# An encoder layer on eight cores: first tiles split whole, value copies on ScalarE, finer pieces around the two residual sums

**Profile.** The page is one execution under the profiler, slowest core; times in us unless marked ns, Lnnn a source line. Parts: engine busy times, 40 slices in busy tenths (PEclk is TensorE's granted clock), DMA queues, the critical chain, the costliest instruction groups (busy, mean ns, idle before and its releaser), DMA issues.

```text
span 266.5 us, 3606 instructions; the slowest of 8 cores (262.1 to 266.5 us)
## 1 busy us (share of the span) xinstructions
PE 254.6 (96%) x1256; PEld 204.7 (77%) x1256; DVE 214.3 (80%) x274; ACT 186.9 (70%) x283; POOL 43.8 (16%) x44
## 2 busy tenths in 40 slices
PE   7699999999899999999999999999999999999990
PEld 6588897766577788789787678888887878888790
DVE  1399537889999867484789897989898999997974
ACT  4298339779479535354678698888879878876772
POOL 1010059304035000001030047030503000000000
PEclk9979999999999999999999999999999999999998
DMA  6899999897496207566269909999999999999302
GB/s 138 237 326 314 274 314 299 270 279 272 144 286 261 92 2 210 203 226 250 79 202 298 364 22 315 304 338 343 317 344 330 325 333 334 338 332 319 132 4 79
DMA packets 20050, 65.60 MB, mean 246 GB/s; under 512 B 2368, under 2 KB 3264, under 8 KB 20032
## 3 DMA queue, kind: packets, MB, share of 16 engines
q1 hardware_dynamic: 18416, 61.69, 70.6%
q10 hardware_dynamic: 1296, 3.02, 3.9%
q0 software_dynamic: 320, 0.66, 1.0%
HBM read 64.31 MB, written 0.53 MB: 243 GB/s over the span
## 4 chain that ended last, share of the span: by engine, by line
PE 68%; issue 13%; DMA 6%; POOL 5%; DVE 5%; SPq 1%; ACT 1%; DVEq 0%; POOLq 0%
PE ps L1173 17%; PE ps L1175 17%; PE ps L1179 17%; PE ps L1309 4%; DMA xt<-in_x_t 3%; PE ps L1410 3%; PE ps L1454 3%; PE ps L1420 3%; DMA lb_kept<-lb_small 2%; DVE low L880 1%; PE ps L1348 1%; PE ps L1436 1%; PE ps L1390 1%; DVE k_t L948 1%; POOL rstd_lat L547 1%
## 5 line engine op out<-in xcount | busy, mean ns | idle before, releaser
L880 DVE TENSOR_TENSOR low<-raw,high 128x1024 fp32r<-128x1024 f32 (+2 forms) x108 | 130.8, 1244 | 18.0 <-ACT high L624 17.7
L624 ACT ACTIVATE high<-raw 128x1024 fp32r<-128x1024 f32 (+2 forms) x108 | 110.7, 1046 | 25.8 <-PE ps L1179 20.9
L1173 PE MATMUL ps<-high,hh 128*128 128x512 f32 (+2 forms) x116 | 49.2, 424 | 2.7 <-DVE hl L905 2.4
L1175 PE MATMUL ps<-low,hh 128*128 128x512 f32 (+2 forms) x116 | 43.5, 375 | 0.0
L1179 PE MATMUL ps<-high,hl 128*128 128x512 f32 (+2 forms) x116 | 43.4, 375 | 0.0
L1173 PEld LDWEIGHTS ps<-high,hh 128*128 128x128 f32 x116 | 22.3, 192 | 9.6 <-issue 4.0
L1175 PEld LDWEIGHTS ps<-low,hh 128*128 128x128 f32 x116 | 22.4, 193 | 4.5 <-issue 1.6
L1173 PE MATMUL ps<-high,u_high 128*128 128x512 f32 x64 | 25.4, 398 | 0.0
L1175 PE MATMUL ps<-low,u_high 128*128 128x512 f32 x64 | 25.4, 397 | 0.0
L1179 PEld LDWEIGHTS ps<-high,hl 128*128 128x128 f32 x116 | 22.2, 191 | 4.2
L1179 PE MATMUL ps<-high,u_low 128*128 128x512 f32 x64 | 25.2, 394 | 0.0
(11 more groups left out here) (222 smaller groups left out, 416.5 us busy)
## 6 DMA issues: line engine op xcount, KB each, us to landing
raw<-in_w_stream SPq DMA_DIRECT2D x105, 512.0 KB, 9.3
xt<-in_x_t SPq DMA_DIRECT2D x7, 256.0 KB, 10.6
gains<-in_gain_rows ACTq DMA_DIRECT2D x3, 512.0 KB, 7.0
raw<-in_w_stream SPq DMA_DIRECT2D x3, 416.0 KB, 10.6
w_q<-in_w_uq SPq DMA_DIRECT2D x1, 768.0 KB, 14.6
raw<-in_w_stream SPq DMA_DIRECT2D x2, 256.0 KB, 7.2
lb<-lb_kept POOLq DMA_DIRECT2D x1, 512.0 KB, 10.1
w_kv<-in_w_ukv SPq DMA_DIRECT2D x1, 512.0 KB, 15.6
```

Source lines behind the costliest of these rows:

```text
L624: act.activation(parts_of(n)[0][:, cols], raw[slot][:, cols], ACT.Copy).then_inc(high_made, 1)
L880: dve.tensor_tensor(low_part[:, cols], raw[raw_slot(n)[0]][:, cols], high_part[:, cols].bitcast(F32), ALU.subtract).then_inc(low_made, 1)
L1173: pe.matmul(out, act_high, w_high[:, cols], start=start, stop=False)
L1175: pe.matmul(out, act_high, w_low[:, cols], start=False, stop=False)
```

**Starting point.**

| | before |
|---|---|
| median of 3 runs | 266.46 us (266.2 to 268.97) |
| profiled execution, its own time | 268.53 us |
| its span, slowest core | 266.5 us (cores 262.1 to 266.5) |
| TensorE matmul busy | 254.6 us, 96% |
| VectorE busy | 214.3 us, 80% |
| ScalarE busy | 186.9 us, 70% |
| GpSimd busy | 43.8 us, 16% |
| DMA | 65.60 MB, mean 246 GB/s |

**Reference program.**

```python
def trunk(x, p, lbs, ...):                       # 1 layer, d 1024, two groups of 512 tokens
    h = rmsnorm(x, norm_mix_pre)
    cq, ckv, kr, hq, hff, hfb, hi, hg = split(h @ w_in)
    a = rmsnorm(mla(cq, ckv, kr, q_norm, w_uq, kv_norm, w_ukv, cos, sin), att_out_norm)
    r = hgrn2(hq, hff, hfb, hi, hg, lbs[0], lbs[1], hg_out_norm)
    mix = concatenate([a, r]) @ w_o
    x = x + rmsnorm(mix, norm_mix_post)          # x1 in the kernel
    h = rmsnorm(x, norm_mlp_pre)
    m = square(relu(h @ w_up)) @ w_down          # 4096 wide
    x = x + rmsnorm(m, norm_mlp_post)            # x2 in the kernel
    e = p @ w_ple
    x = x + rmsnorm(e * sigmoid(x @ w_ple_gate), norm_ple)
    return x

def mla(cq, ckv, kr, ...):                       # 8 heads, 96 wide, values 64 wide
    kv = (rmsnorm(ckv, kv_norm) @ w_ukv)         # k_nope and v: the "projections"
    ...                                          # rope, softmax, times v

def hgrn2(...): ...                              # gated linear recurrence, both directions
```

**Change tried.** The two first tiles are loaded by one transfer each and split by one operation on each engine, both ahead of the second block of x. ScalarE instead of VectorE copies the four value projections out of PSUM. x1 and x2 are made in five pieces (128, 128, 256, 256, 256 columns) in other PSUM banks; turning and splitting them alternates with the first three "up" tiles, and with the last "ple" and first "gate" tile. GpSimd instead of VectorE adds epsilon for x1's norm, and the second half of the gain multiplication of x1 comes after the first three pieces.

```diff
-HALVED = 2
-PIECES = 4
-PIECE = D // PIECES
-X1_BANKS = (0, 2, 1, 3)
-X2_BANKS = (0, 1, 4, 5)
+X_PIECES = [(0, 1), (1, 1), (2, 2), (4, 2), (6, 2)]
+PIECES = len(X_PIECES)
+X1_BANKS = (0, 6, 2, 1, 3)
+X2_BANKS = (0, 3, 1, 4, 5)
...
-    s += [("xs", 0), ("half", 0), ("half", 1)]
+    s.append(("xs", 0))
     split(0)
+    split(1)
     s += [("xs", 1), ("x_sq", 0), ("bounds",)]
-    split(1)
     both(0)
...
-    s += [("mix_sq", 1), ("mix_root",), ("mix_fill",), ("high", up + 2), ("mix_gain", 1)] + [("x1", i) for i in range(PIECES)]
-    s += [("x1_turn", i) for i in range(PIECES)]
-    s += [("x1_high", 0), ("x1_high", 1), ("x1_low", 0), ("low", up + 2), ("x1_low", 1)]
-    s += [("x1_high", 2), ("x1_high", 3), ("x1_low", 2), ("x1_low", 3)]
+    s += [("high", up + 2), ("mix_sq", 1), ("low", up + 2), ("mix_root",), ("mix_fill",)]
+    s += [("x1", 0), ("x1_turn", 0), ("x1_high", 0), ("x1", 1), ("x1_turn", 1), ("x1_high", 1), ("x1", 2)]
+    s += [("x1_low", 0), ("mix_gain", 1), ("x1_low", 1), ("x1", 3), ("x1", 4)]
+    s += [("high", up + 3), ("use", up, None), ("x1_turn", 2), ("x1_high", 2), ("x1_low", 2), ("low", up + 3)]
+    s += [("high", up + 4), ("x1_high", 3), ("use", up + 1, None), ("x1_turn", 3), ("x1_turn", 4), ("low", up + 4)]
+    s += [("x1_low", 3), ("x1_high", 4), ("high", up + 5), ("use", up + 2, None), ("low", up + 5), ("x1_low", 4)]
+    s += [("x1_sq",), ("x1_root",)]
...
-    s += [("use", TILES.index(("ple", j)), None) for j in range(2)]
-    s += [("mlp_sq", 1), ("mlp_root",), ("mlp_gain", 1), ("high", FIRST["gate"] + 2)]
-    s += [("x2", i) for i in range(PIECES)]
-    for i in range(PIECES):
-        s += [("x2_turn", i), ("x2_high", i), ("x2_low", i)]
-        if i == 2:
-            s += [("low", FIRST["gate"] + 2)]
+    ple, gate = FIRST["ple"], FIRST["gate"]
+    second = TILES.index(("ple", 1))
+    s += [("use", ple, None), ("use", second, (None, 0)), ("mlp_sq", 1), ("mlp_root",), ("mlp_gain", 1), ("high", gate + 3)]
+    s += [("x2", 0), ("x2_turn", 0), ("x2_high", 0), ("x2", 1), ("use", second, (None, 1)), ("x2_turn", 1), ("x2_high", 1)]
+    s += [("x2", 2), ("x2_low", 0), ("x2", 3), ("x2_low", 1), ("x2", 4), ("use", gate, (None, 0)), ("x2_turn", 2)]
+    s += [("x2_high", 2), ("x2_low", 2), ("low", gate + 3), ("use", gate, (None, 1))]
+    s += [("x2_turn", 3), ("x2_high", 3), ("x2_low", 3), ("x2_turn", 4), ("x2_high", 4), ("x2_low", 4)]
...
-            sp.dma_start(raw[0][:, 0:LAT + Q_LORA], w_stream[0, :, 0:LAT + Q_LORA]).then_inc(half_loaded[0], 16)
-            sp.dma_start(raw[1][:, 0:BANK], w_stream[STREAM_AT["f"], :, 0:BANK]).then_inc(half_loaded[1], 16)
             load(0)
+            load(1)
             for k in range(1, KD):
                 sp.dma_start(xt[:, k, :], x_t[k * P:(k + 1) * P, :]).then_inc(x_loaded[k], 16)
-                load(k)
+                if k > 1:
+                    load(k)
...
                 elif kind == "mix_root":
+                    pool.wait_ge(mix_squared, 2)
+                    pool.tensor_scalar(small["ssq_n"][:, 0:1], small["ssq_n"][:, 0:1], small["ssq_n"][:, 1:2], EPS, ALU.add,
+                                       ALU.add).then_inc(mix_eps, 1)
...
-                elif kind == "half":
-                    n, = args
-                    act.wait_ge(half_loaded[n], 16)
-                    cols = slice(0, tile_width(TILES[n][0]) // 2)
-                    act.activation(high[n][:, cols], raw[n][:, cols], ACT.Copy).then_inc(half_high, 1)
...
+                    elif what == "v":
+                        act.activation(v_att[:, m, :], ps[:, bank, :], ACT.Copy).then_inc(proj_act, 1)
...
-                    if what == "k":
-                        dve.tensor_copy(k_t[0:NOPE, 2 * m + 1, :], ps[NOPE:2 * NOPE, bank, :]).then_inc(proj_dve, 1)
-                    else:
-                        dve.tensor_copy(v_att[:, m, :], ps[:, bank, :]).then_inc(proj_dve, 1)
+                    dve.tensor_copy(k_t[0:NOPE, 2 * m + 1, :], ps[NOPE:2 * NOPE, bank, :]).then_inc(proj_dve, 1)
...
             def use(n, part):
                 kind, j = TILES[n]
-                if n >= HALVED or part[1]:
+                if n or part[1]:
                     pe.wait_ge(low_made, n + 1)
-                elif n:
-                    pe.wait_ge(half_low, 2)
                 else:
-                    pe.wait_ge(half_high, 1)
+                    pe.wait_ge(high_made, 1)
```

More of the change, by code:

```diff
@@ L167 @@
     low.q1 proj_act.5 high.q3 proj_dve.5 proj.6 use.q1 proj_act.6 high.hg0 proj.7 low.q2 decay.2 proj.8 proj_act.7
[L168 to L186, removed]
-"""
+    decay.4 high.hg1 use.q2 proj_act.8 proj.9 high.hg2 low.q3 proj.10 proj_act.9 use.q3 low.hg0 proj.11
@@ new lines @@
+    proj_act.10 q_sig high.hg3 use.hg0 masks job.0 low.hg1 proj_act.11 high.v0 use.hg1 q_mul low.hg2 xq.0 high.v1
+    job.1 use.hg2 job.2 low.hg3 xq.2 high.v2 decay.3 xq.1 use.hg3 score.0 low.v0 hg_sig high.v3 score.1 value.1.0
+    low.v1 ln.2 ln.1 value.1.1 low.v2 ln.3 value.1.2 max.0 exp.0 value.1.3 low.v3 max.1 exp.1 hg_mul value.1.4
+    log.2 value.1.5 value.1.6 value.1.7 p_turn.0 log.1 p_copy.0 first.0 value.2.0 p_turn.1 p_copy.1 first.1
+    value_read.1 mix_keys.1 value.2.1 pv.0 score.2 k_sum max.2 exp.2 value.2.2 pv.1 score.3 level.0 max.3 exp.3
@@ new lines @@
+    grow_keys.0 mix_keys.2 value.2.3 p_turn.2 level.1 pick.0 p_copy.2 value.2.4 p_turn.3 grow.0 p_copy.3 value.2.5
+    log.3 pv.2 score.4 max.4 exp.4 late_loads grow_keys.1 mix_keys.3 value.2.6 pv.3 score.5 level.2 pick.1 max.5
+    exp.5 grow.1 value.2.7 job.3 value_read.2 job_exp.3 p_turn.4 p_copy.4 own_load value.3.0 p_turn.5 p_copy.5
+    kd.3 grow_keys.2 mix_keys.4 level.3 pick.2 job.4 job_exp.4 grow.2 value.3.1 pv.4 score.6 max.6 exp.6 kd.4
+    value.3.2 pv.5 score.7 max.7 exp.7 grow_keys.3 mix_keys.5 level.4 pick.3 job.5 job_exp.5 grow.3 value.3.3
@@ new lines @@
+    p_turn.6 p_copy.6 kd.5 value.3.4 p_turn.7 p_copy.7 grow_keys.4 mix_keys.6 level.5 pick.4 value.3.5 grow.4 pv.6
+    value.3.6 pv.7 grow_keys.5 mix_keys.7 level.6 pick.5 value.3.7 grow.5 att_mul att_sq att_root value_read.3
+    value.0.0 level.7 att_scale value.0.1 state.0 high.wo0 pick.6 value.0.2 state.1 low.wo0 grow.6 s_copy a_turn.0
+    value.0.3 high.wo1 s_add a_high.0 low.wo1 a_low.0 pick.7 value.0.4 value.0.5 high.wo2 low.wo2 value.0.6
+    value.0.7 value_read.0 high.wo3 use.wo0 low.wo3 o.0 o.1 high.wo4 low.wo4 o_sq.0 o_root.0 use.wo1 o_sq.1
@@ L190, in schedule, with piece_of, piece_columns @@
+    o_root.1 high.wo5 o_gate.0 o_gate.1 use.wo2 o_scale.0 o_scale.1 a_turn.1 a_turn.2 low.wo5 a_high.1 a_low.1
+    a_high.2 use.wo3 a_low.2 high.wo6 use.wo4 low.wo6 high.wo7 use.wo5 low.wo7 high.up0 mix_sq.0 use.wo6 low.up0
+    mix_gain.0 high.up1 use.wo7 low.up1
+"""
+def piece_of(k):
+    return sum(first <= k for first, _ in X_PIECES) - 1
+def piece_columns(i):
+    first, count = X_PIECES[i]
+    return slice(first * P, (first + count) * P)
 def schedule():
@@ L248, in schedule @@
     up = FIRST["up"]
-    s += [("mix_sq", 1), ("mix_root",), ("mix_fill",), ("high", up + 2), ("mix_gain", 1)] + [("x1", i) for i in range(PIECES)]
-    s += [("x1_turn", i) for i in range(PIECES)]
-    s += [("x1_high", 0), ("x1_high", 1), ("x1_low", 0), ("low", up + 2), ("x1_low", 1)]
-    s += [("x1_high", 2), ("x1_high", 3), ("x1_low", 2), ("x1_low", 3)]
+    s += [("high", up + 2), ("mix_sq", 1), ("low", up + 2), ("mix_root",), ("mix_fill",)]
[5 more added lines that the diff above has]
+    s += [("x1_sq",), ("x1_root",)]
     for g in range(4):
         for k in range(KD):
-            use("up", KD * g + k)
-            if (g, k) == (0, 2):
-                s += [("x1_sq",), ("x1_root",)]
+            if g or k > 2:
+                use("up", KD * g + k)
             if (g, k) == (2, 0):
@@ L264, in schedule @@
     for j in range(32):
-        use("down", j, ahead=j < 31)
+        use("down", j)
         if j in (2, 4):
@@ L269, in schedule @@
             s += [("mlp_sq", 0), ("mlp_gain", 0)]
-    s += [("use", TILES.index(("ple", j)), None) for j in range(2)]
-    s += [("mlp_sq", 1), ("mlp_root",), ("mlp_gain", 1), ("high", FIRST["gate"] + 2)]
-    s += [("x2", i) for i in range(PIECES)]
-    for i in range(PIECES):
-        s += [("x2_turn", i), ("x2_high", i), ("x2_low", i)]
-        if i == 2:
-            s += [("low", FIRST["gate"] + 2)]
+    ple, gate = FIRST["ple"], FIRST["gate"]
[5 more added lines that the diff above has]
+    s += [("x2_turn", 3), ("x2_high", 3), ("x2_low", 3), ("x2_turn", 4), ("x2_high", 4), ("x2_low", 4)]
     s += [("ple_copy", 0), ("ple_copy", 1)]
     for j in range(8):
-        use("gate", j)
+        if j:
+            use("gate", j)
         if j == 4:
@@ L423, in trunk_kernel @@
         x_loaded = [sem(f"x_loaded{k}") for k in range(KD)]
-        half_loaded = [sem(f"half_loaded{n}") for n in range(HALVED)]
-        half_high, half_low, turns_loaded = (sem(n) for n in ("half_high", "half_low", "turns_loaded"))
```

(62 more changed lines are left out.)

**Predicted.** The prediction took TensorE's chain, almost without idle time between start and tail, as the bound. A loss of 2.0 us less gains of 1.0 and 0.4 gave +0.6 us, so 267.1 us, range 264.3 to 269.4.

**Outcome.** New time over old: 1.0095, so slower.

| | before | after |
|---|---|---|
| first comparison, median | 267.16 us | 270.09 us (268.27 to 271.34) |
| ratio, 95% interval | | 1.0095 [1.0069, 1.0121] |
| second comparison, median | 267.11 us | 268.71 us |
| ratio, 95% interval | | 1.0041 [1.0010, 1.0072] |
| profiled execution, its own time | 268.53 us | 268.69 us |

What follows compares the result with a forecast made beforehand.

Steps and rivals of the forecast that it cites:

- Start: First f rows of block 0 move from 8.76 to 14.1 us; loss 0.6 to 2.9 us, taken as 2.0.
- The least loss: At the start, 0.6 us at full clock: matmuls through at 19.7 us, against about 19.0 before.
- the clock as a danger of the longer wait: At the start, a longer idle stretch may cost more clock: loss up to 2.9 us; strongest slower case 4 us, 270.0 us.
- Value projections: TensorE waited 0.69 us for a VectorE copy and 0.77 us for a queued low part; ScalarE copying gains 1.0 us.
- x1 and x2, transposes between matmuls: Interleaving transposes with matmuls hides their pacing, the added GpSimd step takes part back: gain 0.4 us together.
- The sum: Start, value projections, x1 and x2 together: 2.0 - 1.0 - 0.4 = +0.6 us, so 267.1 us.

**Why the prediction was wrong: the sign of one term, and a core with a fallen clock taken for the usual one.**

**The main cause of the loss.** TensorE's wait for the whole first f tile. The whole tiles alone, put into the kernel before, took 268.68 us, 1.0046 [1.0018, 1.0075] of before. The rest of the change nearly cancels: value copies on ScalarE alone gave 0.9968, and the pieces around x1 and x2 took 0.7 us. With the halves put back the kernel took 266.53 us, 0.9967 of before.

**How the wait becomes time.** In two ways. The front ends about 1.2 us later (start of the first k projection 53.13 us with halves, 54.32 us with whole tiles, medians of 23 cores each on which the clock did not fall). And on some cores TensorE's granted clock went to 0.50 (on core 0 of the kernel after from 11.6 to 15.0 us, when the engine had idled for 0.69, 0.29 and 1.49 us between its first matmuls); those cores reach the same mark at 56.48 us, 2.2 us behind the others with whole tiles. The profiled executions with halves show it on 1 of 24 cores, those with whole tiles and no added matmuls on 9 of 32. The slowest of eight cores sets the time, so both count. With whole tiles and added matmuls on unused data, three ahead of the first latent rows and five in the wait, the f rows still came late, the median core stood at 264.9 us, no core fell and the time was 267.67 us, 1.0001 [0.9976, 1.0026] of before. That is 1.1 us above the 266.53 us with halves put back, which is the price of the late front without a fall. The kernel after, with no matmuls added, stood at 1.0041 and 1.0095 of before in its two comparisons; the 1.1 and 2.5 us by which these lie above 1.0001 are roughly what the falls add.

The Trainium skill, "TensorE: Matmul & The Clock Gate", section "HAM oscillation — how this bites in real kernels", describes a kernel whose compute is shorter than its wait for the next slice, so that the engine's clock falls again and again. This case's trace agrees in kind: on core 0 of the kernel after the clock fell to 0.50 for 3.4 us at the end of the wait for the f tile, though no idle stretch ahead of it was longer than 1.49 us; on each core where it fell so early it did so once. The same page's section "Terms" puts the penalty at the throttled time times one minus the clock ratio: an estimate of 3.4 us x 0.5 = 1.7 us for the low stretch; the cores show 2.2 us, and that the ones that fell had also waited longer may be the rest.

Now the steps of the prediction.

- **Start, loss of 2.0 us (0.6 to 2.9): the sign and the wait were right, its times and its size were not.** The f tile was expected at 11.8 us, since the second x block had landed then behind as many bytes, and the f rows at 14.1. ScalarE could start on the tile at 9.43 us on core 0 of the kernel after, and the f rows came at 11.80 there and between 10.5 and 11.8 on all eight cores. Put into the kernel before alone, the whole tiles cost 1.2 us. The step that failed was to take the start of the slowest core for the usual start. On the other seven cores of the profiled execution of the kernel before, ScalarE began on the second x block between 8.2 and 11.1 us, and TensorE idled at most 0.9 us at a time there; the wait of 2.39 us and the matmul of 0.80 us belonged to the one core whose clock fell. (The least loss is mis-summed by 0.1 us as well: 19.7 less 19.0 is 0.7, not 0.6.) The forecast named the clock as a danger of the longer wait, but put it into the spread of one number and did not ask on how many of the eight cores it would strike.
- **Value projections, ScalarE copying in place of VectorE, gain of 1.0 us: right, measured 0.74 us** from the first k projection to the first score (22.83 to 22.09 us), and 0.85 us in the time of the kernel that had this alone (0.32% of 267.5). ScalarE did have the room.
- **x1 and x2, transposes between matmuls, gain of 0.4 us: wrong in sign, a loss of 0.7 us.** Kernels that differ in nothing but these pieces are 0.8 us apart in the median core, with halves (263.6 against 262.8 us) and with whole tiles (264.65 against 263.9 us). Three parts, read from the timelines and not tried apart: 0.37 us ahead of the first x1 transpose, where the sum with epsilon took GpSimd 0.62 us against VectorE's 0.21; 0.09 us up to the eighth "up" tile; 0.24 us from "ple" to the last matmul. The mistake was to count the pacing of the transposes as idle time that interleaving would hide. The first matmul behind them did come 0.50 us sooner (0.88 us behind the first transpose, not 1.38), but the six transposes left stand between the matmuls on TensorE itself (0.38 and 0.60 us), and the new small pieces bring waits of their own: 0.29 us for ScalarE's first split piece, 0.20 us for the first x2 piece. The forecast mentioned the added GpSimd step but charged less than its measured price.
- **The sum.** By the kernels that had one part alone, and by the marks for x1 and x2, it is +1.2 - 0.9 + 0.7 = +1.0 us, against +0.6 forecast; the second comparison measured 1.0041, 1.1 us. The forecast was added to 266.46 us for the kernel before, which took 267.16 us beside the kernel after, so 0.7 of the 3.0 us that the first comparison lay above it are the starting value. That comparison gave 1.0095, 2.5 us; in it the slowest core's median span was 268.05 us and in the later one 266.4, with nearly the same median core. In six of its ten executions one core had a mean clock of 0.987 or less and ended at 267.7 to 269.3 us, in the later one in three of twelve. So a clock that stayed low for longer, or fell again, on one core is the likely reason, but no trace shows such a core, and why it was more frequent there stays open.

**What to carry to other kernels.**

On a kernel of several cores read the start of every core, not only of the slowest: the page of the profile shows the slowest core, here one on which the clock had fallen, and a change in the length of a wait is worth what it does to the chance that one core goes wrong. Split the very first tile so that TensorE has something to do while the rest lands, and if it must wait, matmuls on unused data can cost less than the wait with a fallen clock (here 1.0001 of before with them, 1.0041 and 1.0095 without). Before moving a small operation to another engine to free the first, read what that engine takes for it when it stands on the chain.

**What the runs showed of the hardware that was not expected.**

Two cores of one execution with the same last wait can fare differently. In the profiled execution of the kernel after, core 5 waited just as long for the f tile as core 0 did (1.49 us there):

```profile
11.42 0.50 PE L1176 MATMUL ps<-high,hh 128*128 128x512 f32 x1 [1.46 <-DVE low L894]
12.23 0.40 PE L1176 MATMUL ps<-high,hh 128*128 128x512 f32 x1
```

and kept the full clock, while core 0 ran at half. What differed was the time before that wait: core 5 had idled 0.23 us between its first matmuls, core 0 0.69 and 0.29 us. That alone does not do it: core 1 had idled 0.73 and 0.28 us, then waited only 0.32 us for the f tile and kept the full clock too. With whole tiles and no added matmuls, the nine cores that fell had idled 2.1 to 2.7 us in all ahead of the f rows, the longest stretch under 1.5 us on seven of the nine, and the other 23 cores 0.25 to 2.15 us; but one core with added matmuls had idled 2.7 us and did not fall.

A one-column add took GpSimd 0.62 us and VectorE 0.21 us.
